# The low-rank gate of a gated-linear-attention decoder on eight cores: its projection spread over four column groups of the array

## The chip, the cores and the metric

The kernel is one program that runs on all 8 NeuronCores of one Trainium2 chip, each with its own share of the data and the same weights. Cores 0 to 3 are one die, cores 4 to 7 the other; no core sends anything to another. The metric is device microseconds of the slowest core for one execution, as the median of several.

## The reference

One step of a 4-layer decoder trunk. Layers 0 and 2 mix by pooling, layers 1 and 3 by gated linear attention; a SwiGLU feed-forward part stands behind each. What the change touches is the forget gate of the attention layers:

```
proj  = u @ w_in                            # u: normed rows, 1024 wide; w_in 1024 x 3088
a_low = proj[..., 3072:]                    # the last 16 columns
log_a = log_sigmoid(a_low @ w_a2 + b_a) / 16.0     # w_a2 16 x 512, b_a 512
...                                         # four heads of 128 keys: S = diag(a) S + k v, o = q S
o     = rmsnorm(o) * norm_w * silu(r);  y = o @ w_o
```

Each core computes one prompt of 2048 rows and 16 samples of 8 rows, 2176 rows in all.

## The kernel before

**Layout.** Everything lies transposed: `xT` (f32) and `hT` (bf16) hold 1024 channels as 8 chunks of 128 partitions, with the 2176 rows along the free dimension. The rows are cut into five tiles, four of 512 and one of 128 (the samples). Tiles 0, 1 and the sample tile make the first half, tiles 2 and 3 the second; a layer runs as two phases, one for each half, and there are phases of mixer and of feed-forward for each. A unit of the attention is one head of one tile: 20 units in each of the two attention layers, 40 in all.

**Order of the work.** Six streams of steps (F feed-forward, O pooling, N norm of the attention layers, P projections, B outputs, S sample states) are merged into one list by a string written out by hand (`ORDER`). Every engine goes through this one list and carries out its own part of each step, so the order of TensorE's instructions is fixed, and feed-forward steps of one half lie between the attention steps of the other. PSUM's eight banks are handed out along the same list. A class `Engine` records waits and drops one that an earlier wait of the same engine covers; the last wait of an instruction is fused with it, the others stand ahead of it as instructions of their own. Since all matmuls go through its method, they carry its line: L527; all of ScalarE's activations carry L535, VectorE's two-tensor operations L539, its scalar-tensor-tensor operations L547, its memsets L559, and the DMAs that GpSimd or SyncE issue L568.

**The gate.** Step `alow` (once for each tile in each attention layer, 10 in all) multiplies the 16 low-rank columns of `w_in` (tile `WAL`, 8 chunks of 128 x 16) with the 8 chunks of `hT` and adds all 8 products up in partitions 0 to 15 of one bank. ScalarE copies them into rows 0 to 15 of `AL`; row 16 of `AL` is 1.0 from a memset at the start. Function `gate` (once for each unit, 40 in all, in the steps `g1ab` and `mid`) multiplies `WA`, 17 x 128 of it, with `AL`: 16 rows are `w_a2`, the 17th is `b_a`. ScalarE then takes Exp of the negative (`gate_exp`) and Ln of one plus that (`gate_log`), VectorE sums along the row, and two more Exp give the decays with which the queries and keys are scaled.

**Weights of the gate.** GpSimd's step `gate_w` loads `WAL`, `w_a2` and `b_a` with three DMAs, once for each attention layer, in the queue that also issues all the other weight loads (`fslot`, `gslot`).

**Other buffers that the change's waits speak of.** `vt` holds the values of one unit; ScalarE's step `v` writes it, the output step `o` of the same unit reads it on TensorE, and for the sample units VectorE reads it as well (into `vm`). `At` is the masked attention, written by VectorE in the step `att` and read by `o`. `qtb` has two buffers of scaled queries, written by VectorE in the step `q`, read by `att`, `o`, and for samples by `os`. The semaphore `of` counts the outputs done, `osf` the sample-state parts of outputs, `vmd` the copies into `vm`, `init` the memsets and scalings of the start.

Of the kernel before, what the change touches and what calls it, by code (L numbers as in the profile page):

```python
# [8 lines left out]
BF16 = mybir.dt.bfloat16  # L9
AF = mybir.ActivationFunctionType  # L10
ALU = mybir.AluOpType
# [3 lines left out]
NCH = 8  # L15
# [10 lines left out]
HCOL = {0: 0, 1: 512, 4: 1024, 2: 0, 3: 512}  # L26
HMAX = 1152
# [3 lines left out]
V_FIN = 64  # L31
V_PSC = 72
V_GNW = 88
NVEC = 104
C_ID = 0
C_MASK_P = 128
C_MASK_S = 256
# [557 lines left out]
def build_program():  # L595
    nc = bass.Bass("TRN2", target_bir_lowering=False, dynamic_dma_scratch_size=4096)

    def din(name, shape):
        return nc.dram_tensor(name, list(shape), F32, kind="ExternalInput").ap()
# [13 lines left out]
    b_a = din("gla_b_a", [2, 512])  # L613
    w_o = din("gla_w_o", [2, D, D])
    w1 = din("ffn_w1", [4, D, DFF])
    w3 = din("ffn_w3", [4, D, DFF])
# [10 lines left out]
    units = gla_units()  # L627
# [4 lines left out]
    with stack:  # L632
        def sb(name, shape, dt):
            return stack.enter_context(nc.sbuf_tensor(name, list(shape), dt))

        xT = sb("xT", [128, NCH, NT], F32)
        hT = sb("hT", [128, NCH, NT], BF16)
# [4 lines left out]
        rstd = [sb("rstd%d" % i, [128, 512], F32) for i in range(2)]  # L642
        vecs = sb("vecs_sb", [128, NVEC], F32)
        cst = sb("cst", [128, NCONST], F32)
        smk = sb("smk", [128, NSCAN], BF16)
        idb = sb("idb", [128, 128], BF16)
        onesb = sb("onesb", [128, 128], BF16)
        AL = sb("AL", [32, HMAX], BF16)
        WA = sb("WA", [17, 512], BF16)
        WAL = sb("WAL", [128, 8, 16], BF16)  # L650
        ARENA_BYTES = 41216
        arena = sb("arena", [128, ARENA_BYTES // 4], F32)
        arena_b = arena.bitcast(BF16)
# [42 lines left out]
        e1 = GA.f(512)  # L696
# [27 lines left out]
        def vcol(base, idx):  # L724
            return vecs[:, base + idx: base + idx + 1]
# [61 lines left out]
        def tensor_program(pe):  # L787
            def take(st):

                for read in st.until:  # L790
                    if read is not None:
                        pe.wait_ge(S[read[0]], read[1])
                return [psum[b] for b in st.banks]
# [101 lines left out]
            def alow(st):  # L895
                t0, n = STS[st.t]
                b, = take(st)
                pe.wait_ge(S["w_gate"], 48 * (st.l // 2 + 1))
                at = K.mix_norm[st.l, st.t]
                for k in range(NCH):  # L900
                    pe.wait_ge(S["apN"], at + k + 1)
                    ins = pe.matmul(b[0:16, 0:n], WAL[:, k, :], hT[:, k, t0:t0 + n], start=(k == 0), stop=(k == NCH - 1))
                ins.then_inc(S["al"], 1)

            def gate(u, b):
                pe.wait_ge(S["w_gate"], 48 * (u.j + 1))
                pe.wait_ge(S["ald"], K.mix_norm[u.l, u.t] // 8 + 1)
                pe.matmul(b[:, 0:u.w], WA[0:17, u.h * 128:(u.h + 1) * 128],
                          AL[0:17, HCOL[u.t]:HCOL[u.t] + u.w]).then_inc(S["g1"], 1)

            def g1ab(st):
                gate(st.u, take(st)[0])
# [161 lines left out]
        def scalar_program(act):  # L1074
# [73 lines left out]

            def alow(st):
                n = STS[st.t][1]  # L1150
                act.wait_ge(S["init"], 3)
                act.wait_ge(S["g1"], K.al_free[st.n])
                act.wait_ge(S["al"], st.n + 1)
                act.activation(AL[0:16, HCOL[st.t]:HCOL[st.t] + n], psum[st.banks[0]][0:16, 0:n], AF.Copy).then_inc(S["ald"], 1)

            def gate_exp(u, b):
                if u.n % 20 == 0:
                    pool_over(act, u.j)
                act.wait_ge(S["kd"], u.n)
                act.wait_ge(S["g1"], u.n + 1)  # L1160
                act.activation(e1[:, 0:u.w], b[:, 0:u.w], AF.Exp, scale=-1.0).then_inc(S["ge"], 1)

            def gate_log(u):
                act.wait_ge(S["ge"], u.n + 1)
# [13 lines left out]
            def proj_v(st):  # L1178
                u = st.u
                if not st.banks:  # L1180
                    return
                xs = [x for x in (2 * st.c, 2 * st.c + 1) if x < u.nt]
                act.wait_ge(S["vf"], u.vn + st.c + 1)
                act.activation(vt[:, xs[0]:xs[0] + len(xs), :],
                               psum[st.banks[0]][:, 0:len(xs) * 256].rearrange("p (t n) -> p t n", t=len(xs)),
                               AF.Copy).then_inc(S["vd"], 1)
# [115 lines left out]
        def vector_program(dve):  # L1302
            dve.wait_ge(S["c_id"], 16)
            dve.tensor_copy(idb[:, :], ident).then_inc(S["init"], 1)
            dve.memset(onesb[:, :], 1.0).then_inc(S["init"], 1)
            dve.memset(AL[:, :], 1.0).then_inc(S["init"], 1)
            dve.wait_ge(S["c_vec"], 16)
            for at, n in ((V_GNW, 16), (V_PSC, 2), (V_PSC + 8, 2)):
                half = vecs[:, at:at + n]
                dve.tensor_single_scalar(half, half, 0.5, ALU.mult).then_inc(S["init"], 1)  # L1310

            def ffn_gate(st):
                n = STS[st.t][1]
# [106 lines left out]

            def pool_mm(st):
                t0, n = STS[st.t]
                dve.wait_ge(S["init"], 6)
# [20 lines left out]

            def q(st):
                u = st.u
                dve.wait_ge(S["ge1"], u.n + 1)
                dve.wait_ge(S["qf"], u.n + 1)
                dve.scalar_tensor_tensor(qtb[u.n % 2][:, 0:u.w], psum[st.banks[0]][:, 0:u.w], 128.0 ** -0.5, Ep[:, 0:u.w],
                                         ALU.mult, ALU.mult).then_inc(S["qd"], 1)  # L1450
# [13 lines left out]
            def att(st):  # L1464
                u = st.u
                mask = cst[:, C_MASK_S:C_MASK_S + 128] if u.smp else cst[:, C_MASK_P:C_MASK_P + 128]
                dve.wait_ge(S["c_cst"], 16)
                dve.wait_ge(S["af"], u.n + 1)
                dve.tensor_tensor(At[:, 0:u.nt, :], psum[st.banks[0]][:, 0:u.w].rearrange("p (t n) -> p t n", t=u.nt),
                                  mask.unsqueeze(1).broadcast_to([128, u.nt, 128]), ALU.mult).then_inc(S["atd"], 1)  # L1470
# [30 lines left out]

            def gated(st):
                u = st.u
                dve.wait_ge(S["init"], 4)
# [54 lines left out]
        def gpsimd_program(pool):  # L1559
# [64 lines left out]

            def gate_w(st):
                j = st.l // 2
                pool.wait_ge(S["init"], 3)
# [199 lines left out]
```

## Time and profile before

| | |
|---|---|
| median of 3 runs | 2757.73 us (2754.91 to 3107.28) |
| the profiled execution | 2779.97 us |
| its span on core 3, the slowest | 2778.4 us (the cores: 2738.9 to 2778.4) |
| TensorE busy in that span | 2704.6 us, 97% |
| VectorE, ScalarE, GpSimd busy | 59%, 38%, 13% |

The profiled execution is the one whose rows are quoted; its own time is 22.2 us above the median of the other runs. The span runs from the first to the last instruction of a core, so that 1.6 us of the execution lie outside it. Busy time of TensorE is the union of the matmuls' durations; a matmul's duration includes its way through the array, so that consecutive ones overlap in the rows.

### The profile page before, as it was taken

The page shows a single profiled execution, that of the slowest core. Times are in us where ns is not written, and L with a number is a line of the kernel's source. Part 1 is how long each engine was busy: PE and PEld are TensorE (multiplying, and loading weights), DVE is VectorE, ACT ScalarE, POOL GpSimd, SP SyncE. Part 2 cuts the span into 40 slices and gives each one's busy share as a digit, 9 for nine tenths or more (in the row PEclk, how much of TensorE's full clock was granted, in tenths as well). Part 3 has the DMA queues.
Part 4 walks back from the last instruction along what each step waited for, and adds up shares of the span by engine and source line. Part 5 has one row for each costly group of instructions (what it writes and reads, how often), then busy time and mean ns, then how long its engine had stood idle before and what let it go on. Part 6 is the DMA issues. An engine that isn't in the chain of part 4 may idle for free.

```text
span 2778.4 us, 39454 instructions; the slowest of 8 cores (2738.9 to 2778.4 us)
## 1 busy us (share of the span) xinstructions
PE 2704.6 (97%) x15780; PEld 1386.9 (50%) x15780; DVE 1631.9 (59%) x2801; ACT 1052.4 (38%) x1735; POOL 371.6 (13%) x479
## 2 busy tenths in 40 slices
PE   6989999999999999999999999999999999999998
PEld 3444455555545555544444555555544555555444
DVE  5766256566677557677457425656657766664334
ACT  5342143434554444333223214443445544432112
POOL 1020101121111011111111110112111111010110
PEclk8988899999999999999999999999999999999999
DMA  8384545887677446546555644577856644345663
GB/s 196 36 99 61 77 51 68 137 120 109 107 117 94 56 63 78 90 63 82 78 68 69 84 63 57 67 127 120 120 107 117 85 65 63 48 61 116 78 88 85
DMA packets 409618, 241.00 MB, mean 87 GB/s; under 512 B 44958, under 2 KB 398654, under 8 KB 409404
## 3 DMA queue, kind: packets, MB, share of 16 engines
q0 software_dynamic: 365936, 181.70, 52.7%
q1 hardware_dynamic: 43212, 56.56, 6.5%
q8 instruction: 126, 2.06, 0.3%
q14 instruction: 56, 0.46, 0.1%
q10 hardware_dynamic: 288, 0.22, 0.0%
HBM read 392.20 MB, written 28.83 MB: 152 GB/s over the span
## 4 chain that ended last, share of the span: by engine, by line
PE 87%; DVE 5%; DMA 4%; ACT 3%; issue 1%; SPq 0%; POOL 0%; DVEq 0%; ACTq 0%; POOLq 0%
PE ps L527 86%; DVE hT L547 2%; DMA fslot<-ffn_w 2%; DMA ngs<-arena 1%; ACT L535 1%; ACT arena L535 1%; ACT hT L535 1%; PE ps L531 1%; DVE arena L547 1%; DMA hT<-xin 1%; DVE arena L551 0%; DVE arena L539 0%; DVE hT L539 0%; DVE gb L539 0%; DVE xT L547 0%
## 5 line engine op out<-in xcount | busy, mean ns | idle before, releaser
L527 PE MATMUL ps<-hT,fslot 128*128 128x512 bf16 (+1 forms) x7040 | 1368.9, 353 | 31.4 <-DVE hT L547 17.5
L527 PEld LDWEIGHTS ps<-hT,fslot 128*128 128x128 bf16 x7040 | 634.8, 99 | 710.7 <-issue 72.5
L527 PE MATMUL ps<-gb,fslot 128*128 128x512 bf16 (+1 forms) x3376 | 650.3, 351 | 7.6 <-DVE gb L539 4.6
L535 ACT ACTIVATE fth<-ps 128x512 f32<-128x512 f32 (+1 forms) x440 | 231.9, 531 | 870.8 <-PE ps L527 843.4
L539 DVE TENSOR_TENSOR gb<-fth,ps 128x512 bf16<-128x512 f32 (+1 forms) x440 | 266.8, 607 | 460.2 <-PE ps L527 428.7
L568 POOL DMA_DIRECT2D fslot<-ffn_w x270 | 234.8, 871 | 1789.7 <-PE ps L527 1700.2
L527 PEld LDWEIGHTS ps<-gb,fslot 128*128 128x128 bf16 x3376 | 303.7, 98 | 324.3 <-issue 22.8
L539 DVE TENSOR_TENSOR xT<-ps,xT 128x512 f32<-128x512 f32 (+1 forms) x576 | 326.5, 608 | 120.0 <-PE ps L527 119.1
L535 ACT ACTIVATE arena<-arena 128x256 bf16<-128x256 f32 (+4 forms) x445 | 217.8, 514 | 373.8 <-DVE arena L547 127.4
L535 ACT ACTIVATE arena<-ps 128x512 f32<-128x512 f32 (+7 forms) x383 | 192.5, 529 | 257.7 <-PE ps L527 229.2
L527 PE MATMUL ps<-hT,gslot 128*128 128x512 bf16 (+1 forms) x1440 | 287.7, 348 | 2.0 <-DVE hT L539 1.5
L547 DVE SCALAR_TENSOR_TENSOR fth<-fth,ps 128x512 f32<-128x512 f32 (+1 forms) x220 | 132.5, 602 | 182.6 <-ACT fth L535 181.7
L535 ACT ACT_TABLE_LOAD x159 | 204.0, 1283 | 17.1 <-DVE arena L539 12.4
L535 ACT ACTIVATE hT<-xT 128x1024 bf16<-128x1024 f32 (+1 forms) x180 | 157.4, 920 | 116.0 <-DVE xT L547 68.4
L527 PEld LDWEIGHTS ps<-hT,gslot 128*128 128x128 bf16 x1440 | 129.8, 98 | 139.3 <-issue 6.6
L547 DVE SCALAR_TENSOR_TENSOR xT<-ps,xT 128x512 f32<-128x512 f32 (+1 forms) x240 | 137.5, 605 | 98.3 <-PE ps L527 97.8
L547 DVE SCALAR_TENSOR_TENSOR arena<-arena,ps 128x256 f32<-128x256 f32 (+2 forms) x200 | 105.0, 529 | 92.7 <-ACT arena L535 92.1
L547 DVE SCALAR_TENSOR_TENSOR hT<-xT,vecs_sb,rstd 128x512 bf16<-128x512 f32 (+1 forms) x240 | 142.9, 666 | 10.5 <-ACT rstd L535 10.5
L527 PE MATMUL ps<-arena,gslot 128*128 128x512 bf16 (+1 forms) x640 | 137.0, 347 | 1.0 <-DVE arena L539 1.0
L527 PE MATMUL ps<-gslot,hT 128*128 128x256 bf16 x1088 | 130.1, 273 | 0.0
L527 PEld LDWEIGHTS ps<-gslot,hT 128*128 128x128 bf16 x1088 | 103.8, 98 | 20.5 <-issue 4.5
L527 PE MATMUL ps<-arena 128*128 128x128 bf16 (+4 forms) x1112 | 97.6, 223 | 0.4 <-DVE gb L539 0.4
(64 smaller groups left out, 1203.4 us busy)
## 6 DMA issues: line engine op xcount, KB each, us to landing
fslot<-ffn_w POOLq DMA_DIRECT2D x234, 512.0 KB, 7.7
gslot<-gla_w_in POOLq DMA_DIRECT2D x32, 512.0 KB, 8.6
arena<-sg_in SPq DMA_DIRECT2D x64, 256.0 KB, 3.0
ngs<-arena SPq DMA_DIRECT2D x64, 256.0 KB, 3.8
fslot<-ffn_w POOLq DMA_DIRECT2D x36, 384.0 KB, 6.4
y<-arena SPq DMA_DIRECT2D x17, 512.0 KB, 3.3
gslot<-gla_w_in POOLq DMA_DIRECT2D x32, 256.0 KB, 5.9
gslot<-gla_w_o POOLq DMA_DIRECT2D x16, 512.0 KB, 7.8
```

The source lines that it names most:

```text
L527: return self._fused(self.e.matmul(out, lhsT, rhs, start=start, stop=stop))
L531: return self._fused(self.e.transpose(out, in_, ident))
L535: return self._fused(self.e.activation(out, in_, func, bias=bias, scale=scale))
L539: return self._fused(self.e.tensor_tensor(out, in0, in1, op))
L547: return self._fused(self.e.scalar_tensor_tensor(out, in0, scalar, in1, op0, op1))
L568: return self.e.dma_start(out=out, in_=in_)
```

## The change

The eight products of `alow` no longer add up in the same 16 partitions. Chunk k goes to the partitions 32 (k mod 4) to 32 (k mod 4) + 31 of the bank, so that four groups of 32 partitions each add up two chunks. The stationary operand is 32 columns of `WAL` from column 16 k on: the 16 of chunk k and, with them, the 16 of chunk k+1 (for the last chunk 16 columns of zeros). ScalarE copies all 128 partitions into `AL`. `WA` has 128 rows: `w_a2` four times, at rows 0, 32, 64 and 96, and zeros elsewhere, so that the expansion product of `gate`, now over 128 rows, adds the four partial sums and drops the foreign 16 columns of each group. The bias is no longer a 17th row: it comes in as 8 more columns of `vecs`, is negated at the start and is the bias of ScalarE's Exp. `gate_w` issues five DMAs instead of three. Several waits are added, on ScalarE in the step `v` and on VectorE in the steps `q` and `att`.

```diff
-        AL = sb("AL", [32, HMAX], BF16)
-        WA = sb("WA", [17, 512], BF16)
-        WAL = sb("WAL", [128, 8, 16], BF16)
+        AL = sb("AL", [128, HMAX], BF16)
+        WA = sb("WA", [128, 512], BF16)
+        WAL = sb("WAL", [128, 144], BF16)
@@ tensor: alow
-                    ins = pe.matmul(b[0:16, 0:n], WAL[:, k, :], hT[:, k, t0:t0 + n], start=(k == 0), stop=(k == NCH - 1))
+                    group = b[k % 4 * 32:k % 4 * 32 + 32, 0:n]
+                    ins = pe.matmul(group, WAL[:, 16 * k:16 * k + 32], hT[:, k, t0:t0 + n], start=(k < 4), stop=(k >= 4))
@@ tensor: gate
-                pe.matmul(b[:, 0:u.w], WA[0:17, u.h * 128:(u.h + 1) * 128],
-                          AL[0:17, HCOL[u.t]:HCOL[u.t] + u.w]).then_inc(S["g1"], 1)
+                pe.matmul(b[:, 0:u.w], WA[:, u.h * 128:(u.h + 1) * 128],
+                          AL[:, HCOL[u.t]:HCOL[u.t] + u.w]).then_inc(S["g1"], 1)
@@ scalar: alow, gate_exp, proj_v
-                act.activation(AL[0:16, HCOL[st.t]:HCOL[st.t] + n], psum[st.banks[0]][0:16, 0:n], AF.Copy).then_inc(S["ald"], 1)
+                act.activation(AL[:, HCOL[st.t]:HCOL[st.t] + n], psum[st.banks[0]][:, 0:n], AF.Copy).then_inc(S["ald"], 1)
+                act.wait_ge(S["init"], 8)
-                act.activation(e1[:, 0:u.w], b[:, 0:u.w], AF.Exp, scale=-1.0).then_inc(S["ge"], 1)
+                act.activation(e1[:, 0:u.w], b[:, 0:u.w], AF.Exp, bias=vcol(V_BA, u.j * 4 + u.h), scale=-1.0).then_inc(S["ge"], 1)
+                act.wait_ge(S["of"], u.n)
+                if u.n > 0 and units[u.n - 1].smp:
+                    act.wait_ge(S["vmd"], units[u.n - 1].sn + 1)
@@ vector: start, q, att
-            dve.memset(AL[:, :], 1.0).then_inc(S["init"], 1)
+            dve.memset(WA[:, :], 0.0).then_inc(S["init"], 1)
+            dve.memset(WAL[:, 128:144], 0.0).then_inc(S["init"], 1)
-            for at, n in ((V_GNW, 16), (V_PSC, 2), (V_PSC + 8, 2)):
+            for at, n, by in ((V_GNW, 16, 0.5), (V_PSC, 2, 0.5), (V_PSC + 8, 2, 0.5), (V_BA, 8, -1.0)):
+                if u.n > 1:
+                    dve.wait_ge(S["of"], u.n - 1)
+                    if units[u.n - 2].smp:
+                        dve.wait_ge(S["osf"], 8 * units[u.n - 2].sn + 8)
+                dve.wait_ge(S["of"], u.n)
@@ gpsimd: gate_w
-                pool.dma_start(WAL[:, :, :], w_in[j].rearrange("(k p) n -> p k n", p=128)[:, :, 3072:3088]).then_inc(S["w_gate"], 16)
-                pool.dma_start(WA[0:16, :], w_a2[j]).then_inc(S["w_gate"], 16)
-                pool.dma_start(WA[16:17, :], b_a[j:j + 1, :]).then_inc(S["w_gate"], 16)
+                pool.dma_start(WAL[:, 0:128].rearrange("p (k n) -> p k n", k=8), w_in[j].rearrange("(k p) n -> p k n", p=128)[:, :, 3072:3088]).then_inc(S["w_gate"], 16)
+                for group in range(4):
+                    pool.dma_start(WA[32 * group:32 * group + 16, :], w_a2[j]).then_inc(S["w_gate"], 16)
```

The counts of `w_gate` and `init` that other steps wait for follow from this (80 for 48, and one or four more of `init`).

## Rows read from the trace of the kernel before

**Rows 1.** The page: busy times, TensorE by slices, and the chain that ended last.

```profile
PE 2704.6 (97%) x15780; PEld 1386.9 (50%) x15780; DVE 1631.9 (59%) x2801; ACT 1052.4 (38%) x1735; POOL 371.6 (13%) x479
...
PE 87%; DVE 5%; DMA 4%; ACT 3%; issue 1%; SPq 0%; POOL 0%; DVEq 0%; ACTq 0%; POOLq 0%
```

**Rows 2.** Five stretches; the second and fourth hold the attention layers.

```profile
core 3: us, PE busy (x) PEld busy (x) DVE busy (x) ACT busy (x) POOL busy (x), PEclk, DMA share, GB/s
0.00:384.00 384.00, 347.82 (x1836) 176.91 (x1837) 218.45 (x359) 129.79 (x203) 48.91 (x76) 0.89 0.58 89
384.00:1036.00 652.00, 642.49 (x3941) 335.84 (x3938) 418.69 (x748) 307.06 (x534) 97.26 (x119) 0.99 0.66 96
...
1700.00:2362.00 662.00, 650.39 (x3981) 338.93 (x3979) 425.75 (x759) 307.12 (x535) 97.31 (x119) 0.99 0.64 95
```

**Rows 3.** TensorE's groups by line and shape: the gate's forms.

```profile
L527 PE MATMUL ps<-hT,WAL 128*16 128x512 bf16 x64 | 15.1, 379 | 0.0
L527 PE MATMUL ps<-AL,WA 17*128 17x512 bf16 x32 | 12.3, 384 | 0.0
L527 PE MATMUL ps<-AL,WA 17*128 17x128 bf16 x8 | 1.8, 224 | 0.0
L527 PE MATMUL ps<-hT,WAL 128*16 128x128 bf16 x16 | 1.2, 219 | 0.0
```

**Rows 4.** Timeline from 382 us (start us, us, what, idle before): the first alow and gate.

```profile
384.45 1.89 PE L527 MATMUL ps<-hT,WAL 128*16 128x512 bf16 x8
386.27 1.51 PE L527 MATMUL ps<-gb,fslot 128*128 128x128 bf16 x24
386.38 0.59 ACT L535 ACTIVATE AL<-ps 16x512 bf16<-16x512 f32 x1 [10.09 <-PE ps L527]
387.72 0.38 PE L527 MATMUL ps<-AL,WA 17*128 17x512 bf16 x1
```

**Rows 5.** TensorE's timeline from 421 us: an alow of the sample tile.

```profile
422.22 0.61 PE L527 MATMUL ps<-hT,WAL 128*16 128x128 bf16 x8
422.76 0.61 PE L527 MATMUL ps<-arena 128*128 128x256 bf16 x4
```

**Rows 6.** TensorE's timeline from 465 us: a gate between full-width matmuls.

```profile
464.75 1.24 PE L527 MATMUL ps<-gb,fslot 128*128 128x512 bf16 x5
465.92 0.39 PE L527 MATMUL ps<-AL,WA 17*128 17x512 bf16 x1
466.24 0.60 PE L527 MATMUL ps<-arena,onesb 128*128 128x512 bf16 x2
```

**Rows 7.** TensorE's timeline from 800.5 us: a gate behind a sample-state product.

```profile
801.15 0.38 PE L527 MATMUL ps<-arena 32*128 32x512 bf16 x1
801.16 0.39 PE L527 MATMUL ps<-AL,WA 17*128 17x512 bf16 x1
801.48 0.39 PE L527 MATMUL ps<-hT,fslot 128*128 128x512 bf16 x1
```

**Rows 8.** TensorE's timeline from 2507 us: matmuls of 8 columns.

```profile
2507.42 0.94 PE L527 MATMUL ps<-onesb,hT 128*128 128x8 bf16 x32
```

**Rows 9.** TensorE's waits in the first attention stretch, 384 to 1036 us.

```profile
PE ps L527 <- DVE hT L547: 5.1, 5, 3.0
PE ps L527 <- DVE gb L539: 2.8, 3, 2.3
```

**Rows 10.** Timeline from 850 us: the alow and gate ahead of a stall.

```profile
854.66 1.89 PE L527 MATMUL ps<-hT,WAL 128*16 128x512 bf16 x8
...
857.48 0.38 PE L527 MATMUL ps<-AL,WA 17*128 17x512 bf16 x1
...
857.90 0.60 ACT L535 ACTIVATE arena<-ps 128x512 f32<-128x512 f32 x1 [0.48 <-PE ps L527]
...
865.38 0.88 PE L527 MATMUL ps<-gb,fslot 128*128 128x128 bf16 x4 [2.31 <-DVE gb L539]
```

**Rows 11.** GpSimd's timeline from 285 us: the gate's weight loads.

```profile
286.37 0.53 POOL L568 DMA_DIRECT2D WA<-gla_w_a  x1
286.88 0.51 POOL L568 DMA_DIRECT2D WA<-gla_b_a  x1
288.95 0.93 POOL L568 DMA_DIRECT2D fslot<-ffn_w  x1 [1.56 <-PE ps L527]
```

**Rows 12.** VectorE's timeline from 486 us and ScalarE's from 485 us: `vm`, then `vt`.

```profile
485.00 1.22 DVE L539 TENSOR_TENSOR arena<-arena,cst 128x1024 bf16<-128x1024 bf16 x1
...
493.00 0.60 ACT L535 ACTIVATE arena<-ps 128x512 bf16<-128x512 f32 x1 [0.22 <-PE ps L527]
```

More of the change, by code:

```diff
@@ L33 @@
 V_GNW = 88
-NVEC = 104
+V_BA = 104
+NVEC = 112
 C_ID = 0
@@ L612, in build_program @@
     w_a2 = din("gla_w_a2", [2, 16, 512])
-    b_a = din("gla_b_a", [2, 512])
     w_o = din("gla_w_o", [2, D, D])
@@ L897, in alow @@
                 b, = take(st)
-                pe.wait_ge(S["w_gate"], 48 * (st.l // 2 + 1))
+                pe.wait_ge(S["w_gate"], 80 * (st.l // 2 + 1))
                 at = K.mix_norm[st.l, st.t]
@@ L901, in alow @@
                     pe.wait_ge(S["apN"], at + k + 1)
-                    ins = pe.matmul(b[0:16, 0:n], WAL[:, k, :], hT[:, k, t0:t0 + n], start=(k == 0), stop=(k == NCH - 1))
+                    group = b[k % 4 * 32:k % 4 * 32 + 32, 0:n]
+                    ins = pe.matmul(group, WAL[:, 16 * k:16 * k + 32], hT[:, k, t0:t0 + n], start=(k < 4), stop=(k >= 4))
                 ins.then_inc(S["al"], 1)
             def gate(u, b):
-                pe.wait_ge(S["w_gate"], 48 * (u.j + 1))
+                pe.wait_ge(S["w_gate"], 80 * (u.j + 1))
                 pe.wait_ge(S["ald"], K.mix_norm[u.l, u.t] // 8 + 1)
-                pe.matmul(b[:, 0:u.w], WA[0:17, u.h * 128:(u.h + 1) * 128],
-                          AL[0:17, HCOL[u.t]:HCOL[u.t] + u.w]).then_inc(S["g1"], 1)
+                pe.matmul(b[:, 0:u.w], WA[:, u.h * 128:(u.h + 1) * 128],
+                          AL[:, HCOL[u.t]:HCOL[u.t] + u.w]).then_inc(S["g1"], 1)
             def g1ab(st):
@@ L1150, in alow @@
                 n = STS[st.t][1]
-                act.wait_ge(S["init"], 3)
                 act.wait_ge(S["g1"], K.al_free[st.n])
                 act.wait_ge(S["al"], st.n + 1)
-                act.activation(AL[0:16, HCOL[st.t]:HCOL[st.t] + n], psum[st.banks[0]][0:16, 0:n], AF.Copy).then_inc(S["ald"], 1)
+                act.activation(AL[:, HCOL[st.t]:HCOL[st.t] + n], psum[st.banks[0]][:, 0:n], AF.Copy).then_inc(S["ald"], 1)
             def gate_exp(u, b):
@@ L1305, in vector_program @@
             dve.memset(onesb[:, :], 1.0).then_inc(S["init"], 1)
-            dve.memset(AL[:, :], 1.0).then_inc(S["init"], 1)
+            dve.memset(WA[:, :], 0.0).then_inc(S["init"], 1)
+            dve.memset(WAL[:, 128:144], 0.0).then_inc(S["init"], 1)
             dve.wait_ge(S["c_vec"], 16)
-            for at, n in ((V_GNW, 16), (V_PSC, 2), (V_PSC + 8, 2)):
-                half = vecs[:, at:at + n]
-                dve.tensor_single_scalar(half, half, 0.5, ALU.mult).then_inc(S["init"], 1)
+            for at, n, by in ((V_GNW, 16, 0.5), (V_PSC, 2, 0.5), (V_PSC + 8, 2, 0.5), (V_BA, 8, -1.0)):
+                part = vecs[:, at:at + n]
+                dve.tensor_single_scalar(part, part, by, ALU.mult).then_inc(S["init"], 1)
             def ffn_gate(st):
@@ L1422, in pool_mm @@
                 t0, n = STS[st.t]
-                dve.wait_ge(S["init"], 6)
+                dve.wait_ge(S["init"], 7)
                 for m in range(2):
@@ L1503, in gated @@
                 u = st.u
-                dve.wait_ge(S["init"], 4)
+                dve.wait_ge(S["init"], 5)
                 for c in range(2):
@@ L1626, in gate_w @@
                 j = st.l // 2
-                pool.wait_ge(S["init"], 3)
+                pool.wait_ge(S["init"], 4)
                 pool.wait_ge(S["al"], 5 * j)
                 pool.wait_ge(S["g1"], 20 * j)
-                pool.dma_start(WAL[:, :, :], w_in[j].rearrange("(k p) n -> p k n", p=128)[:, :, 3072:3088]).then_inc(S["w_gate"], 16)
-                pool.dma_start(WA[0:16, :], w_a2[j]).then_inc(S["w_gate"], 16)
-                pool.dma_start(WA[16:17, :], b_a[j:j + 1, :]).then_inc(S["w_gate"], 16)
+                pool.dma_start(WAL[:, 0:128].rearrange("p (k n) -> p k n", k=8), w_in[j].rearrange("(k p) n -> p k n", p=128)[:, :, 3072:3088]).then_inc(S["w_gate"], 16)
+                for group in range(4):
+                    pool.dma_start(WA[32 * group:32 * group + 16, :], w_a2[j]).then_inc(S["w_gate"], 16)
             def gla_step(st):
@@ L1801 @@
     vecs = np.concatenate([_colvec(norm_mix), _colvec(norm_ffn), _colvec(norm_final), _colvec(pool_scale),
-                           _colvec(gla_norm)], axis=1)
+                           _colvec(gla_norm), f(gla_b_a).reshape(8, 128).T], axis=1)
     assert vecs.shape == (128, NVEC)
@@ L1806 @@
         "vecs": vecs, "consts": consts, "scanm": _scan_masks(), "pool_w": f(pool_w), "gla_w_in": f(gla_w_in), "gla_w_a2": f(gla_w_a2),
-        "gla_b_a": f(gla_b_a), "gla_w_o": f(gla_w_o), "ffn_w1": f(ffn_w1), "ffn_w3": f(ffn_w3), "ffn_w2": f(ffn_w2),
+        "gla_w_o": f(gla_w_o), "ffn_w1": f(ffn_w1), "ffn_w3": f(ffn_w3), "ffn_w2": f(ffn_w2),
     }
```

## The prediction

> **What bounds the kernel now.** I read the page first: TensorE is busy for 97% of the span and holds 87% of the chain that ended last, VectorE comes next with 59% and 5% [rows 1]. An edit off TensorE is therefore worth little, and what TensorE no longer does is worth nearly all of its time. The stretches say where that holds: in the two that contain the attention layers TensorE is busy for 642.49 of 652.00 us and 650.39 of 662.00 us [rows 2]. So 21 us of idle time in 1314 us could swallow a gain, and no more. Its clock is not at issue there: granted 0.99, the upper of its two levels (2.4 GHz) [rows 2]. Then the groups by shape: the gate's own matmuls together are 15.1 + 12.3 + 1.8 + 1.2 = 30.4 us busy, 1.1% of the span [rows 3]. That is the ceiling of everything the change can remove, and it already says that no gain of 2% (55 us) is possible, which is about what a measurement of this kernel can tell from no change.
>
> In the groups one thing stands out: the 32 expansion products of 512 columns are 12.3 us busy, 384 ns each, their whole duration, while the 64 of `alow` are 15.1 us, 236 ns each at a duration of 379 [rows 3]. The latter overlap one another; the former overlap with hardly anything. The timelines show why.
>
> **Part 1, the expansion product (40 times).** At 465 us a gate lies between full-width streams [rows 6]. Five matmuls take 1.24 us; with 0.38 for the last one it starts at 465.61 and the gate at 465.92, 0.31 later. The normal distance of two such matmuls is (1.89 - 0.38) / 7 = 0.216 us [rows 4], so 0.09 is lost going in. From the gate to the next start it is 0.32, so 0.10 is lost coming out. The same at 387.72 us, where the next product starts at 388.04. By the exact starts of all 40, the excess is 0.196 to 0.198 us for 36 of them. What is peculiar to this matmul is its 17 rows: the forms with 128 rows and 128 columns follow each other without this loss. I take it that the array is set to another shape for it and back, and runs empty each time. With 128 rows in `WA` and `AL` it has the shape of its neighbours. Gain: 36 x 0.197 = 7.1 us.
>
> The Trainium skill, TensorEngine Tiling (Array Packing), section Tiling Modes, has a rule for it: changing the tiling mode drains TensorE. The trace agrees, at 0.09 and 0.10 us a change.
>
> The other four gates (two in each attention layer) stand directly behind a sample-state product of 32 rows. There the trace shows 801.15 and 801.16 us: the gate starts 0.01 us after it and costs nothing of its own [rows 7]. With 128 rows this ends: the state product still pays for its own change of shape, and the gate takes its distance of 0.216 us (twice) or, for 128 columns, (1.51 - 0.22) / 23 = 0.056 us (twice), where (1.51, 24 matmuls) is from [rows 4]. Loss 0.5 us. Part 1: 7.1 - 0.5 = 6.6 us.
>
> **Part 2, alow (10 times).** Before: 8 products in one group of 16 columns, 384.45 to the next start at 386.27, 1.82 us [rows 4]. Of this 8 x 0.216 = 1.73 is the distance and 0.09 the change back; the change in lies before it. Both changes stay, since 32 columns are still not 128. What may go is the distance within a set of four, if groups of the array run side by side. The trace of before has no case of column groups side by side. From below the nearest row is that of row groups, 0.01 us between starts [rows 7]; from above it is no overlap, 0.216. Between them lies the shortest distance of full-width matmuls that have almost no work, (0.94 - 0.17) / 31 = 0.025 us with 8 columns [rows 8], which I take as the price of issuing a weight load and a matmul. Chunk 4 must follow chunk 0 in its own group, 0.22 us later; chunk 7 then starts at 0.22 + 3 x 0.025 = 0.29 us, and the next stream 0.31 us after that (0.216 and the change back). That is 0.60 instead of 1.82: 1.22 us each, 9.8 us for the eight tiles of 512. With 0.01 us between starts it would be 10.1, with 0.056 (what 128-column matmuls keep) 9.0, with no overlap 0.
>
> The sample tile takes 422.22 to 422.76, 0.54 us [rows 5], for 8 products of 128 columns. With 0.025 between starts it is 7 x 0.025 + 0.15 = 0.33: 0.2 us, twice, 0.4 us. Part 2: 10.2 us.
>
> The Trainium skill, TensorE: Matmul & The Clock Gate, section Part 3: Packing small matmuls, gives a measured 2.38 times for three column groups at 512 columns. An estimate by that page: 1.73 / 2.38 = 0.73 us, so 1.0 us an alow and 8.0 for the eight tiles, where the rows give 9.8. No run here shows it yet.
>
> **Part 3, what is added.** ScalarE's copy into `AL` has 128 partitions instead of 16; its time goes with the 512 columns, 0.59 us before [rows 4]; other copies of 512 from PSUM with 128 partitions take 0.60 [rows 12]. Nothing. It ends 386.97, the gate starts 387.72 [rows 4]: 0.75 us of cover. Since alow's end and what lies between the two move together, that cover stays. Exp with a column as bias: the same activation, nothing. The memset of `AL` goes, a larger one of `WA` comes, at a time when all wait for the first rows of x: nothing.
>
> GpSimd issues two more DMAs for each layer, 2 x 0.53 = 1.1 us, in the queue ahead of the `fslot` loads. The next load had waited 1.56 us for TensorE [rows 11], which hides it; without that cover it would be 2.1 us in all. The weights are needed 97 us later.
>
> The added waits: I followed the list of steps. The output step of unit n-1 comes before the `v`, `att` and `q` of unit n (for `q`, that of n-2) on TensorE, which goes through the list in order, so `of` and `osf` are met by the time the wait of before is. The wait for `vmd` is the only one on another engine: `vm` is done at 486.22 and the copy into `vt` starts at 493.00 [rows 12]; the closest of the eight has some 4.8 us. So about 63 waits (39 on VectorE for `att`, 8 for `osf`, 16 on ScalarE) cost their issue alone, which lies in those engines' 41% and 62% of idle time [rows 1]. Zero; if none were hidden and each delayed TensorE by 0.025 us, 1.6 us.
>
> **What is late next.** Stalls that VectorE sets are 5.1 and 2.8 us in the first attention stretch [rows 9]. A gain ahead of one is lost only if the stall's chain did not start from TensorE. The clearest case: alow at 854.66 and a gate at 857.48 stand ahead of a stall of 2.31 us at 865.38, but ScalarE's first Exp of that chain at 857.90 was itself released by TensorE after 0.48 us of idling [rows 10]. So at least 0.48 of 1.22 + 0.20 is kept, at most 0.9 lost, and it comes twice. I take 1 us lost in all; the bounds are 0 and twice (1.42 + 0.4), some 4 us.
>
> **The sum.** 6.6 + 10.2 - 1 = 15.8 us. The profiled execution took 2779.97 us, so an execution like it would take 2764.2. It is 22.2 us slower than the median of the runs, 2757.73; the gain counts matmuls and does not depend on that, so the median goes to 2741.9, call it 2742. As a share, 0.6%.
>
> **The rivals.** (a) *The column groups don't run side by side.* The weight loads or the streams of the four could serialize. For it: no row shows column groups together, and each group now streams another chunk of `hT`, which row groups don't. Against: [rows 7]. Then only part 1 is left: 2757.7 - 6.6 + 1 = 2752. The same page of the Trainium skill has a rule that leans this way: a weight load overlaps with matmuls in flight only when its row group differs, and here all four have all the rows.
>
> (b) *Slower: each change of column group empties the array.* Place: the 7 changes within each of 10 alows, 70 in all. Price at full emptiness: a matmul's whole duration instead of its distance, 0.38 - 0.216 = 0.163 us for 512 columns (56 times), 0.219 - 0.056 = 0.163 for 128 (14 times), 11.4 us. Less the 6.6 of part 1: 4.8 slower, 2762.5. It decides from 6.6 / 70 = 0.094 us a change on, and a change of shape costs just that, 0.09 to 0.10 [rows 6]. Against: between the row groups of one shape no such loss is seen [rows 7].
>
> (c) *The gain is real and is swallowed.* TensorE's idle time in the attention stretches would grow by it. For it: VectorE's stalls stand right behind alow [rows 10]. At its bound of 4 us: 2745. Were all of it swallowed, 2757.
>
> **How the numbers follow.** Forecast, the groups overlap and nearly all of it arrives: 0.72. (a) 0.12, (b) 0.06, (c) with 5 us or more lost 0.06, something not listed 0.04. The likeliest is 2742. Its own range is from the bounds 9.0 to 10.1 of part 2, 0 to 4 of loss and the scatter of the runs (2754.91 to 2757.73 for two of three, and 0.8% for the profiled one): 2732 to 2751. For 8 times in 10 it must reach into (a): 2730 to 2758. With the ceiling of 30.4 us [rows 3] a gain of 55 us has no source, and (b) costs 5: faster by over 2% 0.02, within 2% 0.96, slower by over 2% 0.02.
>
> **What would show each step right or wrong.** Part 1: the expansion product appears as 128 x 128, and its 32 of 512 columns fall from 12.3 us busy to about 7 (216 ns each, overlapped), with the four behind a state product 0.2 us later than it. Part 2: an alow of 8 products takes some 0.67 us in the timeline instead of 1.89, the starts of the first four 25 ns apart or less, the fifth at 0.22 us; about 1.9 us would be (a), 3 us (b). Part 3: VectorE and ScalarE show no new idle time behind `of`, `osf` or `vmd`. The loss: TensorE's idle time in the two attention stretches grows by 1 us, not by 4 or more. The prediction is wrong if the median stays above 2752 with alow at 0.67 us, for then (c) holds, or if alow keeps its 1.89.

## The result and the profile after

The changed kernel took 2745.43 us as the median of 6 runs, beside 2758.47 us for the kernel before: ratio 0.9953, 95% interval 0.9938 to 0.9968, so 13.0 us less (8.8 to 17.1). In a second series it was 0.9956 (0.9943 to 0.9968) of 2761.53 us. The profile taken with the first series had a granted clock of 0.84 to 0.86 on the cores of both dies, so the rows below are of the run e1_after, the same kernel at 0.99, on its slowest core, 7.

The page of e1_after, against [rows 1]: the shares are within a point of what they were, TensorE is busy 34 us less (2704.6 before; a part of that is the first stretch, with a granted clock of 0.89 on the core shown before [rows 2] and 0.96 on this one).

```profile
span 2752.3 us, 39517 instructions; the slowest of 8 cores (2725.2 to 2752.3 us)
...
PE 2670.5 (97%) x15780; PEld 1379.7 (50%) x15780; DVE 1629.7 (59%) x2803; ACT 1055.2 (38%) x1735; POOL 373.1 (14%) x483
```

Its timeline from 358 us, TensorE's rows with those of weight loads and ScalarE among them, answers to [rows 4]. An alow now goes from 358.12 to the next start at 358.67, 0.55 us instead of 1.82. The gate starts 1.35 us after that stream and the next stream 0.22 us after the gate, where it was 0.32.

```profile
358.12 0.12 PEld L528 LDWEIGHTS ps<-hT,WAL 128*32 128x32 bf16 x8
358.12 0.62 PE L528 MATMUL ps<-hT,WAL 128*32 128x512 bf16 x8
...
358.67 1.51 PE L528 MATMUL ps<-gb,fslot 128*128 128x128 bf16 x24
358.79 0.60 ACT L536 ACTIVATE AL<-ps 128x512 bf16<-128x512 f32 x1 [8.83 <-PE ps L528]
...
360.02 0.38 PE L528 MATMUL ps<-AL,WA 128*128 128x512 bf16 x1
360.24 1.50 PE L528 MATMUL ps<-gb,fslot 128*128 128x128 bf16 x24
```

TensorE's groups by line and shape, against [rows 3]: alow's 64 products fell from 15.1 to 4.9 us, the expansion product did not move (12.3 to 12.2), though it is what part 1 is about. The part on why the prediction came out as it did comes back to that.

```profile
L528 PE MATMUL ps<-AL,WA 128*128 128x512 bf16 x32 | 12.2, 380 | 0.0
L528 PE MATMUL ps<-hT,WAL 128*32 128x512 bf16 x64 | 4.9, 384 | 0.0
...
L528 PE MATMUL ps<-hT,WAL 128*32 128x128 bf16 x16 | 0.6, 224 | 0.0
```

A gate behind a state product, against [rows 7]: 771.88 and 772.20, so it starts 0.32 us later instead of 0.01.

```profile
771.88 0.39 PE L528 MATMUL ps<-arena 32*128 32x512 bf16 x1
772.20 0.39 PE L528 MATMUL ps<-AL,WA 128*128 128x512 bf16 x1
772.43 1.24 PE L528 MATMUL ps<-hT,fslot 128*128 128x512 bf16 x5
```

GpSimd's loads, against [rows 11]: four DMAs of `w_a2` take 1.98 us, and the next `fslot` load still had 1.80 us of idle time ahead of it on this core (0.08 to 2.0 us on the others). On every core with complete records the `fslot` load after that one is issued at the same place in TensorE's order as before.

```profile
265.55 1.98 POOL L569 DMA_DIRECT2D WA<-gla_w_a  x4
269.33 0.93 POOL L569 DMA_DIRECT2D fslot<-ffn_w  x1 [1.80 <-issue]
```

**A balance over both attention stretches.** Both kernels issue the same 15,780 matmuls in the same order, so the distances between consecutive starts can be compared one by one. The table adds them up from the first alow of an attention layer to its last gate, both layers, mean over the cores whose records are complete; "alow" and "gate" count the distances ahead of and behind their matmuls. It is worked out from the records of the traces, one profiled execution of each kernel.

```
us             total    alow    gate    all other matmuls   cores
before        1305.1    17.8    19.5    1267.8              6
e1_after      1291.3     7.0    13.2    1271.1              6
e2_gate128    1300.6    17.8    13.2    1269.5              6
e3_alow_only  1296.5     7.0    19.5    1270.0              6
e4_no_waits   1291.9     7.0    13.2    1271.6              6
e7_pairs      1290.8     7.1    13.2    1270.5              6
e9_halves     1295.4    10.7    13.2    1271.5              6
e8_state128   1285.2     7.0    12.8    1265.4              6
```

So the edited matmuls give back 10.8 + 6.3 = 17.1 us, the others take 3.3 us more, and 13.8 us remain. The cores of one run differ by 0.8 to 1.8 us (standard deviation) in the total, so that a difference between two means of six cores is uncertain by some 0.8 us. The edited matmuls' columns don't scatter: on all six cores they agree within 0.1 us. The distances in "all other matmuls" do.

### The profile page after: what moved, and what is told of

It reads as the page before. It is cut to its first block, busy times and chain, and to the rows that moved or that the text cites. A ratio compares the mean times of both kernels' runs of the same rounds, so it can differ in the third digit from the quotient of the medians.

```text
span 3148.9 us, 39517 instructions; the slowest of 8 cores (3108.5 to 3148.9 us)
## 1 busy us (share of the span) xinstructions
PE 3097.5 (98%) x15780; PEld 1508.5 (48%) x15780; DVE 1643.6 (52%) x2803; ACT 1060.4 (34%) x1735; POOL 375.0 (12%) x483
## 4 chain that ended last, share of the span: by engine, by line
PE 94%; DVE 3%; DMA 2%; ACT 1%; issue 1%; SPq 0%; POOL 0%; DVEq 0%; POOLq 0%; ACTq 0%
PE ps L528 93%; DMA fslot<-ffn_w 1%; DVE hT L548 1%; PE ps L532 1%; DMA hT<-xin 0%; DVE xT L548 0%; DVE arena L552 0%; DVE arena L548 0%; ACT rstd L536 0%; ACT arena L536 0%; ACT L536 0%; DVE hT L540 0%; ACT hT L536 0%; DVE gb L540 0%; SPq L569 0%
## 5 line engine op out<-in xcount | busy, mean ns | idle before, releaser
L528 PE MATMUL ps<-hT,fslot 128*128 128x512 bf16 (+1 forms) x7040 | 1569.0, 389 | 15.1 <-DVE hT L548 8.8
L528 PEld LDWEIGHTS ps<-hT,fslot 128*128 128x128 bf16 x7040 | 689.9, 107 | 831.1 <-issue 661.3
L528 PE MATMUL ps<-gb,fslot 128*128 128x512 bf16 (+1 forms) x3376 | 749.7, 387 | 5.7 <-DVE gb L540 3.0
L528 PEld LDWEIGHTS ps<-gb,fslot 128*128 128x128 bf16 x3376 | 330.0, 106 | 391.6 <-issue 311.6
L528 PE MATMUL ps<-hT,gslot 128*128 128x512 bf16 (+1 forms) x1440 | 337.1, 391 | 0.3 <-DVE xT L540 0.2
L536 ACT ACTIVATE arena<-ps 128x512 bf16<-128x512 f32 (+6 forms) x343 | 175.0, 529 | 357.7 <-PE ps L528 326.3
L528 PEld LDWEIGHTS ps<-hT,gslot 128*128 128x128 bf16 x1440 | 143.1, 107 | 172.7 <-issue 155.5
L528 PE MATMUL ps<-arena,gslot 128*128 128x512 bf16 (+1 forms) x640 | 158.3, 388 | 0.0
L528 PE MATMUL ps<-gslot,hT 128*128 128x256 bf16 x1088 | 151.7, 301 | 0.0
L528 PE MATMUL ps<-arena 128*128 128x128 bf16 (+4 forms) x1112 | 109.0, 239 | 0.0
```

The costliest lines, as they stand in the source:

```text
L528: return self._fused(self.e.matmul(out, lhsT, rhs, start=start, stop=stop))
L536: return self._fused(self.e.activation(out, in_, func, bias=bias, scale=scale))
```

## The experiments

All were timed against the kernel before on the same chip. The edits are shown without the counts of `init` that follow from them; what else is left out is said in the line that starts with `@@ ...`. Two series: e1, e2, e3, e8 (before: 2761.53 us), and e4 to e7 (2760.36 us); e9 alone.

**e1_after**: the changed kernel, no edit.

> The changed kernel as it is, once more, for an interval and for a profile at the upper clock. Theory (both parts work, 1 us lost in stalls): 15 to 16 us below before, ratio 0.9943; an alow of 512 columns takes 0.54 us to the next start instead of 1.82 (its groups start 3 to 4 ns apart at the lower clock already), an expansion product 0.216. Rival (c), the gain is swallowed: TensorE's idle time in the two attention stretches is 4 us or more above the 21 us of before, and the gain is 13 us or less.

Measured: 0.9956 (0.9943 to 0.9968), 12.2 us less. The measured gain alone decides nothing: its interval, 8.8 to 15.7 us, touches theory's 15 to 16 and holds the rival's 13 or less. Alow took 0.55 us, as theory had it; the loss is 3.3 us in the balance, between theory's 1 and the rival's 4. The idle time did not show it: between the first alow and the last gate of the two layers its median over the six cores went from 20.3 to 21.1 us.

**e2_gate128**: part 1 alone.

```diff
-        AL = sb("AL", [32, HMAX], BF16)
-        WA = sb("WA", [17, 512], BF16)
+        AL = sb("AL", [128, HMAX], BF16)
+        WA = sb("WA", [128, 512], BF16)
@@ gate
-                pe.matmul(b[:, 0:u.w], WA[0:17, u.h * 128:(u.h + 1) * 128],
-                          AL[0:17, HCOL[u.t]:HCOL[u.t] + u.w]).then_inc(S["g1"], 1)
+                pe.matmul(b[:, 0:u.w], WA[:, u.h * 128:(u.h + 1) * 128],
+                          AL[:, HCOL[u.t]:HCOL[u.t] + u.w]).then_inc(S["g1"], 1)
@@ start
+            dve.memset(WA[:, :], 0.0).then_inc(S["init"], 1)
```

> Part 1 alone: the kernel before with WA and AL of 128 rows (AL's further rows 1.0, WA's further rows 0, the bias still in row 16); alow, loads and waits as before. Theory: 36 x 0.197 less 0.54 = 6.6 us below before, ratio 0.9976, and the four gates behind a state product start 0.2 to 0.3 us after it. Rival (the cost that I took for a change of shape belongs to the small number of rows in another way, or is swallowed): within 2 us of before.

Measured: 0.9984 (0.9975 to 0.9994), 4.4 us less (1.7 to 6.9), and 4.5 in the balance: 6.3 at the gates (19.5 to 13.2), 1.7 lost elsewhere (1267.8 to 1269.5), rounded. With 128 rows the loss around the 36 gates is gone, so it hung on the number of rows. That it is the change and not the small number itself is not tested by this run; the rows of before say so: a gate of 17 rows costs nothing behind a product of 32 [rows 7], and the narrow products of alow keep 0.216 us among themselves and lose at their two ends only [rows 4].

**e3_alow_only**: part 2 alone.

```diff
-                    ins = pe.matmul(b[0:16, 0:n], WAL[:, k, :], hT[:, k, t0:t0 + n], start=(k == 0), stop=(k == NCH - 1))
+                    group = b[k % 4 * 32:k % 4 * 32 + 32, 0:n]
+                    ins = pe.matmul(group, WAL[:, 16 * k:16 * k + 32], hT[:, k, t0:t0 + n], start=(k < 4), stop=(k >= 4))
@@ ... AL, WAL, ScalarE's copy, the zeros and the load of WAL: as in the change
```

> Part 2 alone: alow in four column groups and the copy of 128 partitions, but the expansion product still over 17 rows, loads and waits as before. It leaves out the partial sums of groups 1 to 3, and takes a foreign row for the bias row. Theory: 8 x 1.28 + 2 x 0.3 = 10.9 us below before, ratio 0.9960. Rival (swallowed where VectorE's stalls stand behind alow): 4 to 6 us below.

Measured: 0.997 (0.9955 to 0.9984), 8.3 us less (4.4 to 12.4, which excludes neither theory's 10.9 nor the rival's 4 to 6); 8.6 in the balance, 10.8 at alow less 2.2 elsewhere, so between the two and nearer to theory. The two parts add up to the whole: 4.4 + 8.3 = 12.7 beside 12.2.

**e4_no_waits**: the changed kernel without its added waits.

```diff
-                act.wait_ge(S["of"], u.n)
-                if u.n > 0 and units[u.n - 1].smp:
-                    act.wait_ge(S["vmd"], units[u.n - 1].sn + 1)
@@ vector q
-                if u.n > 1:
-                    dve.wait_ge(S["of"], u.n - 1)
-                    if units[u.n - 2].smp:
-                        dve.wait_ge(S["osf"], 8 * units[u.n - 2].sn + 8)
@@ vector att
-                dve.wait_ge(S["of"], u.n)
```

> The changed kernel without the waits that it added on of, osf and vmd (TensorE's order of work and the distance of vm and vt in time cover them). Theory (they cost nothing): equal to the changed kernel, 11 to 15 us below before, ratio 0.9955 +- 0.001. Rival (the gain fell short of the 17 us that the matmuls' starts show because of them): 14 to 17 us below before, and fewer small stalls of TensorE at the places where e1_after has them.

Measured: 0.9942 (0.9927 to 0.9957), 16.0 us less. By the measured time alone it could be either: 16.0 lies in the rival's range, but the interval (11.9 to 20.2) holds theory's too. In the balance it is not faster than the changed kernel (1291.9 beside 1291.3), and the other matmuls take 1271.6 us beside 1271.1. So the waits cost nothing that the traces show, and the 3.8 us between the two gains, whose intervals overlap, are not shown to be theirs.

**e5_before_alow5 and e6_after_alow5**: every alow five times over, in the kernel before and in the changed one.

```diff
-                for k in range(NCH):
+                for rep in range(5):
+                  for k in range(NCH):
```

> The kernel before with each alow's eight products done five times over (the last time counts). Theory (TensorE's time arrives at the end nearly whole): 4 x (8 x 1.73 + 2 x 0.45) = 59 us above before, less a few us that now cover stalls: +54 to +59. Rival (stalls swallow a quarter of what is added or removed around alow): +45.

> The changed kernel with each alow's eight products done five times over. In column groups a further set of eight costs two distances, 0.44 us for 512 columns and 0.12 for 128: 4 x (8 x 0.44 + 2 x 0.12) = 15 us above the changed kernel, about +2 us against before. Theory: that, so 53 to 58 us below e5_before_alow5. Rival (groups overlap only in a first set, because PSUM or the weight loads can't keep it up): 30 us or more above the changed kernel.

Measured: 1.0209 (1.0189 to 1.023), 57.7 us above before (from two executions), and 0.9991 (0.9981 to 1.0001), 2.5 us below before and 9.7 above e1_after. Counted as in the balance, alow's distances take 76.7 us in e5 (17.8 in before) and 21.7 in e6 (7.0 in e1_after), so 58.9 and 14.7 us more, which is what theory had; the totals of e6 and e1_after differ by 13.0 us. TensorE's timelines, of e5 first; one record of the 40 is missing in it. 8.51 us to the next start in e5, 2.27 in e6.

```profile
359.66 8.58 PE L527 MATMUL ps<-hT,WAL 128*16 128x512 bf16 x39
368.17 1.51 PE L527 MATMUL ps<-gb,fslot 128*128 128x128 bf16 x24
```
```profile
363.25 2.34 PE L528 MATMUL ps<-hT,WAL 128*32 128x512 bf16 x40
365.52 0.68 PE L528 MATMUL ps<-gb,fslot 128*128 128x128 bf16 x9
```

By the records the four further sets take 6.91 us in e5 (8.73 to the next start where its records are complete, less 1.83) and 1.73 in e6 (2.28 less 0.55): a factor of 4.0, kept up over 40 products. And what is added to TensorE in e5 arrives nearly whole, 57.7 of 58.9 us. The rivals of both fall.

**e7_pairs**: chunk k in group k // 2.

```diff
-                    group = b[k % 4 * 32:k % 4 * 32 + 32, 0:n]
-                    ins = pe.matmul(group, WAL[:, 16 * k:16 * k + 32], hT[:, k, t0:t0 + n], start=(k < 4), stop=(k >= 4))
+                    group = b[k // 2 * 32:k // 2 * 32 + 32, 0:n]
+                    ins = pe.matmul(group, WAL[:, 16 * k:16 * k + 32], hT[:, k, t0:t0 + n], start=(k % 2 == 0), stop=(k % 2 == 1))
```

> The changed kernel with chunk k in group k // 2 instead of k mod 4, so that two products of one group stand next to each other. Theory (order kept, one matmul at a time in a group, groups side by side): starts at 0, 0.22, 0.22, 0.44, 0.44, 0.66, 0.66, 0.87 us, 1.19 us to the next start instead of 0.55, so 8 x 0.64 + 2 x 0.1 = 5 us above the changed kernel at most, 8 below before. Rival (matmuls of free groups are started out of order, past a waiting one): 0.55 us as before, no difference.

Measured: 0.9952 (0.9936 to 0.9968), no difference to the changed kernel; the rival was right. TensorE's timeline shows eight products in 0.62 us, 0.56 to the next start. Their starts are at 0, 7, 13, 20 ns and at 227, 233, 240, 246 ns. The records don't name the chunk. But where all eight products of 512 columns lie in one group, in before and e5, they never start closer than 0.21 us to each other, so the second four here must be those that stand second in their pairs: chunk 2 started some 0.22 us ahead of chunk 1, which is before it in the program.

```profile
359.75 0.62 PE L528 MATMUL ps<-hT,WAL 128*32 128x512 bf16 x8
360.31 1.51 PE L528 MATMUL ps<-gb,fslot 128*128 128x128 bf16 x24
```

**e9_halves**: two groups, one half after the other.

```diff
-                    group = b[k % 4 * 32:k % 4 * 32 + 32, 0:n]
-                    ins = pe.matmul(group, WAL[:, 16 * k:16 * k + 32], hT[:, k, t0:t0 + n], start=(k < 4), stop=(k >= 4))
+                    group = b[k // 4 * 32:k // 4 * 32 + 32, 0:n]
+                    ins = pe.matmul(group, WAL[:, 16 * k:16 * k + 32], hT[:, k, t0:t0 + n], start=(k % 4 == 0), stop=(k % 4 == 3))
@@ scalar alow
-                act.activation(AL[:, HCOL[st.t]:HCOL[st.t] + n], psum[st.banks[0]][:, 0:n], AF.Copy).then_inc(S["ald"], 1)
+                act.activation(AL[0:64, HCOL[st.t]:HCOL[st.t] + n], psum[st.banks[0]][0:64, 0:n], AF.Copy).then_inc(S["ald"], 1)
@@ vector start
+            dve.memset(AL[:, :], 0.0).then_inc(S["init"], 1)
```

> The changed kernel with only two column groups, chunks 0 to 3 in the first and 4 to 7 in the second, one half after the other in the program (ScalarE copies 64 partitions, the others of AL are 0). After e7_pairs, where a product of a free group started 0.22 us ahead of the one before it in the program. Theory (a free group's product overtakes waiting ones, however many there are): starts of the second group some 0.03 us after the first, so four distances in all, 0.87 + 0.1 = 0.97 us to the next start. Rival (it can overtake one waiting product only): product 4 starts when product 2 does, at 0.44 us, 1.4 us to the next start. Rival (overtaking was a matter of e7's weight loads alone): 1.6 us. The whole: 3 to 8 us above the changed kernel, below before.

Measured: 0.995 (0.9934 to 0.9966) and 0.98 us from alow to the next start, in the timeline and by all eight alows of 512. The starts are 0, 13, 226, 240, 442, 456, 658, 671 ns: by the same reasoning chunk 4 starts 13 ns after chunk 0, past three waiting products. Theory holds. Its 3.7 us more than e1_after at alow show in the balance; its ratio is not to be told from that of e1_after.

```profile
359.56 1.05 PE L528 MATMUL ps<-hT,WAL 128*32 128x512 bf16 x8
360.54 1.51 PE L528 MATMUL ps<-gb,fslot 128*128 128x128 bf16 x24
```

**e8_state128**: the changed kernel with the 64 sample-state products over 128 rows too.

```diff
-                    act.activation(khs[:, :], b[:, 0:u.w], AF.Copy).then_inc(S["trd"], 1)
+                    for q in range(4):
+                        ins = act.activation(kh4[32 * q:32 * q + 32, q, :], b[32 * q:32 * q + 32, 0:u.w], AF.Copy)
+                    ins.then_inc(S["trd"], 1)
@@ tensor, eighth
-                pe.matmul(b[:, :], khs[32 * q:32 * q + 32, :],
-                          vm[32 * q:32 * q + 32, (st.k % 2) * 2:(st.k % 2) * 2 + 2, :]).then_inc(S["ef"], 1)
+                pe.matmul(b[:, :], kh4[:, q, :], vm[:, (st.k % 2) * 2:(st.k % 2) * 2 + 2, :]).then_inc(S["ef"], 1)
@@ ... kh4 and its zeros; the masks in BF16 with their loads
```

> The changed kernel, and the 64 sample-state products (32 rows each) made of 128 rows as well: four copies of the keys, each zero outside its 32 rows, so that the array keeps its shape; ScalarE makes four copies of 32 partitions where it made one; the masks are held in BF16 to make room. Theory (each change of shape and back costs 0.197 us): 64 x 0.197 less what was shared with gates = 12 us below the changed kernel, so some 26 us below before, ratio 0.991. Rival (these products stand in stretches where state transfers and VectorE set the pace, so it is swallowed): within 4 us of the changed kernel.

Measured: 0.9932 (0.9919 to 0.9946), 18.8 us below before and 6.6 below e1_after, the fastest of all; in the balance it is 6.1 us below e1_after. The state product now stands among its neighbours at their distance (767.71, 767.92, 768.14). Half of the 12 us came, mainly because I counted 64 lone products. By the records 44 of them stand alone; 12 stand in pairs and 8 in fours of 32 rows, side by side as in [rows 7], and gain nothing or lose: they shared one change of shape and ran some 4 to 8 ns apart, which they give up. For the lone ones, 44 x 0.197 = 8.7 us, less some 0.5 for the others. Around the 64 the distances fell by 8.0 us where no long wait lies, and three that hold a wait grew by 1.2, so 6.8 together. The run also holds the masks in BF16, which VectorE reads; what that alone does was not tried.

```profile
767.71 0.38 PE L528 MATMUL ps<-arena,kh 128*128 128x512 bf16 x1
767.92 0.38 PE L528 MATMUL ps<-AL,WA 128*128 128x512 bf16 x1
768.14 3.62 PE L528 MATMUL ps<-hT,fslot 128*128 128x512 bf16 x16
```

## Why the prediction came out as it did

The forecast was 2742 with a range of 2730 to 2758; 2745.43 was measured, 13.0 us less against 15.8. That closeness shows little by itself: the interval of the gain, 8.8 to 17.1 us, holds the forecast and also rival (c) at its bound. What decides is the balance, where part 1 gave 6.3 us for 6.6, part 2 gave 10.8 for 10.2, and the loss took 3.3 for 1. The intervals of these ratios are 0.1 to 0.2% to either side, so the 2% that the prediction names as what a measurement can tell from no change was too coarse. Step by step:

**Part 1, 6.6 us.** Right in size: 6.3 at the gates (19.5 to 13.2). Its cause, a change of the array's shape, is supported by e2_gate128, which changed the rows alone, and by e8_state128. That the array "runs empty each time" is not shown, though the prediction has the trace agree with it: what the trace shows is that a change costs 0.09 to 0.10 us. At the prediction's own price for an emptied array, in rival (b), it would be 0.163 us, and by the records' modelled ends the matmul ahead still has 0.07 us to go when the gate starts. TensorE's weight loads, of before and then of e1_after, show another candidate. A load starts ahead of its matmul in a full-width stream (here at 359.97 for the gate at 360.02). The load of the narrow gate starts with its matmul, at 465.92, after 0.42 us in which no load ran. It takes 0.09 us, which is the size of the loss.

```profile
465.92 0.09 PEld L527 LDWEIGHTS ps<-AL,WA 17*128 17x128 bf16 x1 [0.42 <-issue]
```
```profile
359.97 0.10 PEld L528 LDWEIGHTS ps<-AL,WA 128*128 128x128 bf16 x1
```

These rows fit a weight load that, at a change of shape, no longer runs beside the matmul ahead. Whether it is the load that sets the 0.09 us, or something that holds back load and matmul alike, was not tried.

One of the two readings that led to part 1 was wrong, too. I took 384 ns of busy time for each expansion product as a sign that it overlaps with hardly anything [rows 3], and forecast that the group would fall to about 7 us. It stayed at 12.2. A group's busy time is the union of its own members; a matmul that stands alone among other groups always counts with its whole duration there. The distance between starts was the right row [rows 6].

**Part 2, 10.2 us.** The groups do run side by side; 10.8 us were measured. The term that was mis-sized is the distance between groups: I took 25 ns, the 8-column matmuls' [rows 8], and it was 3 to 4 ns, nearer to its own lower bound, the row groups' 0.01 us [rows 7]. That made 0.55 us of the 0.60, and 0.23 of the 0.33 for the sample tile. Rivals (a) and (b) are out, by alow's 0.62 us in the timeline and by e6_after_alow5. The estimate from the Trainium skill, TensorE: Matmul & The Clock Gate, section Part 3: Packing small matmuls, with 2.38 times for three groups, was 8.0 us for the tiles of 512; the balance has 10.2 for them (8 x 1.28), a factor of 4 for each further set. The rule of the same section that a weight load overlaps matmuls in flight only with another row group did not hold it up either: all eight loads lie in 0.12 us.

**Part 3, nothing.** Confirmed for the copy (0.60 us), for the loads (on some cores only 0.08 us of the cover was left, but nothing behind came later) and for the waits (e4_no_waits).

**The loss, 1 us.** Too small: 3.3 us in the attention stretches (2.7 to 3.8 in e1_after, e4_no_waits and e7_pairs), within the stated bounds of 0 and 4. This is the step that failed, and with it my sign for it: the idle time grew by 0.8 us, as I had said it would, and the loss was three times that. I looked for stalls with idle time and for one place, behind alow at 865 us. The loss lies in many places of 0.1 to 0.5 us, and much of it in none of TensorE's idle rows. There are two reasons. A stall shorter than what a matmul's duration has beyond the distance (0.38 - 0.216 = 0.16 us) leaves no idle time, and neither does a lower clock.

The stall first. One kind of place is the same on every core: a feed-forward product that waits for VectorE behind a 128-column matmul, 64 matmuls after a gate. It comes twice in each layer and costs 0.12 us each time, 0.5 in all. TensorE's timelines of before, then of e1_after: 0.48 us from start to start, then 0.61.

```profile
681.76 0.22 PE L527 MATMUL ps<-arena 128*128 128x128 bf16 x1
682.24 1.02 PE L527 MATMUL ps<-hT,fslot 128*128 128x512 bf16 x4 [0.27 <-DVE gb L539]
```
```profile
651.02 0.22 PE L528 MATMUL ps<-arena 128*128 128x128 bf16 x1
651.63 1.02 PE L528 MATMUL ps<-hT,fslot 128*128 128x512 bf16 x4 [0.38 <-DVE gb L540]
```

It shows in e2_gate128 and not in e3_alow_only, so it is what a gate ahead of it had won: it seems that VectorE's row of operations does not start from that gate and is not shortened by it. That reading of the cause is argued from the rows; no run moved VectorE's work to test it.

Then the clock, which the prediction set at nothing ("not at issue there", granted 0.99). That 0.99 is a mean over stretches at the upper level and short ones at the lower, 0.50, in which matmuls of 512 columns start 0.43 us apart. The same 25 matmuls behind the same wait for VectorE, in the second attention layer on core 1, of before and then of e1_after, take 4.28 us to the next start and then 5.98; below them the granted clock (the column after the engines) in these 4.28 us of before and in 3.2 us of e1_after.

```profile
2166.06 4.45 PE L527 MATMUL ps<-gb,fslot 128*128 128x128 bf16 x25 [2.32 <-DVE gb L539]
2166.06:2170.34 4.28, 4.28 (x25) 2.16 (x26) 2.69 (x6) 1.64 (x4) 0.47 (x1) 1.00 1.38 177
```
```profile
2145.74 6.14 PE L528 MATMUL ps<-gb,fslot 128*128 128x128 bf16 x25 [2.35 <-DVE gb L540]
2146.70:2149.90 3.20, 3.20 (x9) 1.15 (x8) 1.73 (x5) 1.30 (x3) 0.00 (x0) 0.50 1.45 197
```

At this place it happened on none of the six cores of before and on four of e1_after. Over both attention stretches a core spent 18.2 us at the lower level in before and 21.6 in e1_after, on the mean. What the matmuls in them take beyond their distance at the upper level is, by an estimate from the records, 7.1 and 8.5 us. So some 1.4 of the 3.3 us are the clock's, some 0.5 the four stalls, and the rest is spread over other places. The idle time ahead was nearly the same in both (2.32 and 2.35 us); why the clock fell in one and not in the other stays open.

Outside the attention layers the cores of one run differ by more than the whole gain: 1421.7 to 1457.2 us in before, 1423.2 to 1443.9 in e1_after. TensorE's waits for the `fslot` weights have a large share in that, 1.3 to 11.2 us a core in before and 1.4 to 15.8 in e1_after, and so has the clock on two cores of before (0.98 in the mean of the whole). The measured time is the slowest core's, so it need not follow the 13.8 us of the balance closely; how much of the 12.2 or 13.0 us these two make is open.

## What to carry to other kernels

- A narrow matmul between full-size ones costs two changes of the array's shape, here 0.2 us together. Fill its unused rows with zeros, unless its neighbour has the same narrow form: such a pair shares both.
- A product with few output columns and a long contraction can be split over column groups, if a later product adds the parts for nothing, as the expansion product does here. Eight products of 512 columns fell from 1.83 to 0.55 us, a factor of 3.3; each further eight gained a factor of 4.
- Read what a matmul costs from the distance between starts, not from the busy time of its group, and expect some of a gain of tenths of a microsecond to end at the next stall of another engine. A mean granted clock of 0.99 can hide short stretches at half of it: look at them before putting a loss down to a stall.

## What was not expected of the hardware

Matmuls of different column groups need not start in the order of the program. In e7_pairs a product started 0.22 us ahead of the one before it, in e9_halves chunk 4 went past three waiting ones and started 13 ns after the first; about 3 ns more for each product passed. The Trainium skill, TensorE: Matmul & The Clock Gate, section Part 3, has matmuls start and end in the order of the program; these two runs show otherwise, and the measurement decides. A semaphore that the last product of such a set raises seems safe in these layouts: in all 80 alows (10 on each of 8 cores) of each of e1_after, e7_pairs and e9_halves, the product that raises it is the last to start and, by the records' modelled ends, the last to end. A layout in which the program's last product can overtake others was not run, and would have to be looked at again.
